# One feature row of four with stationary weights 128 columns wide, in the late by-feature units of a decoder layer

## The edit

`by_feature` gets a count of feature rows that take their weights whole: for those one matmul with a stationary operand of 128 columns stands in place of two with 64. The count is 1 in the paired units behind `LAST_PAST` (G 4 to 7), in both branches, the output units and the up units, 34 units in all; elsewhere it stays 0. The product is the same.

```diff
-            def by_feature(dst, n, moving, first, last):
+            def by_feature(dst, n, moving, first, last, whole_rows=0):
 
                 for k in range(4):
-                    for f in range(4):
+                    for f in range(whole_rows):
+                        ins = pe.matmul(dst[:, f, :], raw[SLOT[n]][:, 512 * k + P * f:512 * k + P * (f + 1)], moving(k),
+                                        start=first and k == 0 and f == 0, stop=last and k == 3, skip_group_check=True)
+                    for f in range(whole_rows, 4):
                         for side in range(2):
                             at = 512 * k + P * f + 64 * side
                             ins = pe.matmul(dst[64 * side:64 * side + 64, f, :], raw[SLOT[n]][:, at:at + 64], moving(k),
                                             start=first and k == 0 and f == 0, stop=last and k == 3, skip_group_check=True)
 # paired_unit
-                           half == 0, half == 1).then_inc(unit_done, 1)
+                           half == 0, half == 1, n > LAST_PAST).then_inc(unit_done, 1)
 # branch_unit
-                by_feature(per_query(bank_of(n), 4), n, moving, True, True).then_inc(unit_done, 1)
+                by_feature(per_query(bank_of(n), 4), n, moving, True, True, 1).then_inc(unit_done, 1)
 # out_unit and up_unit, alike: a last argument of 1
```

More of the change, by code:

```diff
@@ L1002, in out_unit @@
                 pe.wait_ge(merged_ready, half + 1)
-                by_feature(per_query(4 + i // 2, 4), n, lambda k: m[:, 4 * half + k, :], half == 0, half == 1).then_inc(unit_done, 1)
+                by_feature(per_query(4 + i // 2, 4), n, lambda k: m[:, 4 * half + k, :], half == 0, half == 1, 1).then_inc(unit_done, 1)
             def up_unit(n, i):
@@ L1011, in up_unit @@
                     pe.wait_ge(u_read, u - UP_BANKS + 1)
-                by_feature(per_query(u % UP_BANKS, 4), n, lambda k: h2T[:, 4 * half + k, :], half == 0, half == 1).then_inc(unit_done, 1)
+                by_feature(per_query(u % UP_BANKS, 4), n, lambda k: h2T[:, 4 * half + k, :], half == 0, half == 1, 1).then_inc(unit_done, 1)
             def down_unit(n, i):
```

## What the kernel has to compute

```python
h = rms_norm(x, pre_mix_norm)
attn_cols, hg_cols, gate_cols = split(h @ w_in)              # 1024 x 8704
y_attn = attention_branch(attn_cols, rel_bias)               # three dilations, merged
y_hgrn = hgrn2_branch(hg_cols, lbs, hgrn_norm)
gates = sigmoid(gate_cols).reshape(B, S, 2, 1024)
merged = gates[:, :, 0] * (y_attn @ w_branch_attn) + gates[:, :, 1] * (y_hgrn @ w_branch_hgrn)
x = x + rms_norm(merged @ w_out, post_mix_norm)
h = rms_norm(x, pre_ffn_norm)
u = h @ w_up                                                 # 1024 x 5632
c = conv_b + causal depthwise conv of width 3 over u
gate, val = split(c)
x = x + rms_norm((gelu(gate) * val) @ w_down, post_ffn_norm)
```

## The kernel as it stood

| what | value |
|---|---|
| median of 3 runs | 363.14 us (362.08 to 365.01) |
| profiled execution, its own time | 362.31 us |
| its span, slowest core (core 6) | 360.5 us (cores 350.7 to 360.5) |
| PE busy | 306.9 us, 85% of the span |
| PEld busy | 265.4 us, 74% |
| DVE / ACT / POOL busy | 45% / 23% / 7% |
| q1 (the loads) | 83.56 MB, 71.3% of 16 engines' span |
| q8 and q14 (instructions) | 36 and 7 packets, 0.59 and 0.06 MB |

### Profiler output for the unedited kernel

The page is one execution under the profiler, slowest core; times in us unless marked ns, Lnnn a source line. Parts: engine busy times, 40 slices in busy tenths (PEclk is TensorE's granted clock), DMA queues, the critical chain, the costliest instruction groups (busy, mean ns, idle before and its releaser), DMA issues.

```text
span 360.5 us, 10108 instructions; the slowest of 8 cores (350.7 to 360.5 us)
## 1 busy us (share of the span) xinstructions
PE 306.9 (85%) x4572; PEld 265.4 (74%) x4572; DVE 163.8 (45%) x306; ACT 82.7 (23%) x130; POOL 23.8 (7%) x31
## 2 busy tenths in 40 slices
PE   0397999999999999999988699964779789988992
PEld 0285899988889898898888678854669568765950
DVE  1667599704662327655722025120041663444334
ACT  0890115150020209021911025000000212001011
POOL 0043327000000010000000100000000000000000
PEclk9998899999999999999999969989869988888886
DMA  7999026973824977586869999799999999999000
GB/s 120 328 321 330 12 101 103 238 219 135 257 95 152 294 270 221 169 293 225 267 222 345 306 338 320 229 305 326 333 341 315 341 325 334 337 318 338 37 2 30
DMA packets 13035, 86.45 MB, mean 240 GB/s; under 512 B 1678, under 2 KB 1806, under 8 KB 3392
## 3 DMA queue, kind: packets, MB, share of 16 engines
q1 hardware_dynamic: 12080, 83.56, 71.3%
q0 software_dynamic: 768, 2.13, 3.0%
q10 hardware_dynamic: 144, 0.11, 0.2%
HBM read 85.51 MB, written 0.28 MB: 238 GB/s over the span
## 4 chain that ended last, share of the span: by engine, by line
PE 76%; issue 7%; DVE 7%; ACT 4%; DMA 4%; SPq 1%; POOL 0%; DVEq 0%; ACTq 0%; POOLq 0%
PE ps L904 28%; PE ps L875 9%; PE ps L877 9%; PE ps L876 9%; PE ps L1022 6%; PE ps L1131 5%; DMA x_raw<-in_xT 4%; PE ps L994 2%; ACT S L561 2%; PE ps L1051 1%; DVE w_lo L611 1%; DVE x_sum L634 1%; ACT x_sq L506 1%; PE ps L1107 1%; ACT xw_hi L500 1%
## 5 line engine op out<-in xcount | busy, mean ns | idle before, releaser
L875 PE MATMUL ps<-xw_hi,w_hi 128*128 128x512 f32 (+1 forms) x128 | 49.1, 384 | 16.6 <-DVE w_lo L625 15.0
L904 PEld LDWEIGHTS ps<-h2T,raw 128*64 128x64 f32 x1408 | 52.6, 157 | 13.5 <-issue 13.3
L904 PE MATMUL ps<-h2T,raw 128*64 128x66 f32 x1408 | 53.6, 244 | 7.6 <-issue 6.5
L876 PE MATMUL ps<-xw_lo,w_hi 128*128 128x512 f32 (+1 forms) x128 | 48.0, 375 | 0.0
L877 PE MATMUL ps<-xw_hi,w_lo 128*128 128x512 f32 (+1 forms) x128 | 47.9, 374 | 0.0
L875 PEld LDWEIGHTS ps<-xw_hi,w_hi 128*128 128x128 f32 x128 | 25.4, 198 | 21.4 <-issue 15.7
L904 PE MATMUL ps<-xq,raw 128*64 128x66 f32 x1152 | 36.6, 223 | 1.1 <-issue 1.1
L904 PEld LDWEIGHTS ps<-xq,raw 128*64 128x64 f32 x1152 | 34.8, 137 | 3.3 <-issue 3.3
L611 DVE TENSOR_TENSOR w_lo<-raw,w_hi 128x2048 fp32r<-128x2048 f32 (+1 forms) x12 | 26.4, 2203 | 7.9 <-ACT w_hi L493 7.6
L877 PEld LDWEIGHTS ps<-xw_hi,w_lo 128*128 128x128 f32 x128 | 25.3, 198 | 4.2
L876 PEld LDWEIGHTS ps<-xw_lo,w_hi 128*128 128x128 f32 x128 | 25.5, 199 | 4.0
(11 more groups left out here) (171 smaller groups left out, 361.3 us busy)
## 6 DMA issues: line engine op xcount, KB each, us to landing
raw<-in_stream SPq DMA_DIRECT2D x74, 1024.0 KB, 9.4
x_raw<-in_xT SPq DMA_DIRECT2D x4, 512.0 KB, 12.0
XR<-in_xr SPq DMA_DIRECT2D x1, 2048.0 KB, 11.7
raw<-in_stream SPq DMA_DIRECT2D x2, 512.0 KB, 12.1
table<-lines_scratch POOLq DMA_DIRECT2D x8, 128.0 KB, 8.0
table<-lines_scratch POOLq DMA_DIRECT2D x4, 194.0 KB, 6.3
con<-in_consts SPq DMA_DIRECT2D x1, 338.5 KB, 14.6
w_ffn<-in_ffn POOLq DMA_DIRECT2D x1, 264.0 KB, 9.4
```

Of the source, the lines that this page charges most:

```text
L875: pe.matmul(dst, w[0], mv[0], start=first and i == 0, stop=False)
L876: pe.matmul(dst, w[0], mv[1], start=False, stop=False)
L904: ins = pe.matmul(dst[64 * side:64 * side + 64, f, :], raw[SLOT[n]][:, at:at + 64], moving(k), start=first and k == 0 and f == 0, stop=las ...
```

## Timing with the edit

The edit cost 12.9% of the run time.

The changed kernel takes 407.96 us (407.4 to 411.42, 4 runs) against 362.61 us in the same session; the ratio is 1.1285, 95% interval 1.1236 to 1.1335. It is 45 us slower, where 361 us was forecast. Executions in which the cores of one die ran longer and at a lower clock than the other's are left out of every comparison, which leaves one execution each of the kernels of experiments 2 and 3.

The account below looks back on a forecast made before the run. Behind the mix of tokens TensorE sets the end, often stopped by late instructions. Terms -3.0 + 1.0 + 1.5 + 2.4 - 3.0, about -1 us, and another 1 us from the clock gave 361 us, range 354 to 369.

Parts of the forecast that it names:

- A wide row costs 2 x 0.111 in place of 4 x 0.031: 34 by-feature units: each wide row adds 0.10 us of array time, 0.4 us per unit, some 14 us in all.
- the lighter loaded array: Up stage: TensorE may be granted more clock than 0.81, taken as another 1 us saved.
- The stops of TensorE without a releaser: Before the by-feature line: 18.8 us idle, read as instructions arriving late, one block per about 127 records.
- The strongest way to the other side: By-feature units: stops do not shrink, 14 us stays less about 2 x 1.5, about 373 us; slower by over 1% had 0.24.

Follow-up runs that it names:

- experiments 2 and 3: Against the changed kernel: all four feature rows wide in the 34 units, 425.6 us; the wide row only in the 18 late up units, 373.57 us.

## Review

### Why the prediction was wrong

**The outcome and its main cause.** The kernel went from 362.6 to 408.0 us. A change between the 64-wide and the 128-wide form of the stationary weights costs TensorE 0.08 to 0.13 us, and the changed kernel makes eight of them in every unit (1 MB of weights: four row blocks, each of one wide matmul and six half-width ones). The stretched units add 1.45 us each at full clock, and in the middle of the kernel they go with a granted clock that stays at half for 41 to 78 us. With the very same matmuls and only two changes of width per unit (the four wide ones first) the kernel took 357.9 us, ratio 0.9883 to the kernel before, and with four changes about 374 us. The unit's time at full clock, where a float32 matmul leaves two records:

| changes of width per unit | unit, us | above 2.43 | per change |
|---|---|---|---|
| 8 (as changed) | 3.47 | 1.04 | 0.13 |
| 4 | 2.88 | 0.45 | 0.11 |
| 2 | 2.59 | 0.16 | 0.08 |

2.43 us is 8 wide records at 0.110 and 48 half records at 0.0323 (from the unit with 2 changes, 1.55 / 48). The kernel before, 64 half records, took 2.02 us. The Trainium skill, "TensorEngine Tiling (Array Packing)", section Key Properties, states that changing the tiling mode drains TensorE, and excepts a mere change of tile. The trace agrees: the halves, which alternate between two tiles, run at 0.032 us a record, and the time beyond the records' own grows with the number of changes of width.

**The step that failed: "A wide row costs 2 x 0.111 in place of 4 x 0.031: 0.10 us more, 0.4 us per unit, some 14 us over 34 units."** The 0.111 us was taken from a row of wide matmuls that followed each other, and it is right for such a row: with all four rows wide the record took 7.09 / 64 = 0.111 us. The Trainium skill, "TensorE: Matmul & The Clock Gate", section LDWEIGHTS, lets the time of a load go with the columns of the stationary operand; by its formula an estimate for 128 columns is 107 ns. At full clock the wide records follow each other 4 ns above that; at a granted clock of 0.50 it is 0.206 us, and there the measurement decides. But a wide row between halves cost (3.47 - 2.02) / 4 = 0.36 us more, which is 49 us over 34 units at full clock, in place of 14. The changes of width stood in the sum at nothing. The price of an operation was read from a place where its neighbours were of its own kind.

**The clock, a second miss.** The prediction gave the lighter loaded array 1 us back. In the up stage, with a down unit behind each pair, the slowest core had 0.81 before and has 1.00 after. That the lighter load did it is not shown, and it was worth little: in the kernel before, two other cores had 1.00 there throughout and took 7.35 and 7.50 us for a pair with its down unit, against 7.45 on the slowest core. But in the stretch from the second branch units to the second up pair the clock stayed at 0.50, the 1.2 GHz level, from 243.6 to 322 us on the slowest core: 78 us. One more core spent 78 us at that level, and the other six 41 to 44 us, from the first up pair on. A row block takes 1.48 us there against 0.87 at full clock, so by an estimate from these two figures those 78 us hold 78 x 0.87 / 1.48 = 46 us of work, and the low level takes about 32 us. Before the clock fell, TensorE had waited for VectorE, for the mixed values or for the residual's norm. The kernel before falls there too, and comes back sooner. With the wide row in these 10 units alone the kernel took 388.4 us; in the 18 late up units alone 373.6 us, with no stretch at 0.50 longer than 14 us. The time at 0.50 goes with the length of a unit:

| kernel (one execution of each) | unit, us | longest stretch at 0.50, by core |
|---|---|---|
| before | 2.02 | 7 to 14 us |
| wide row, 2 changes per unit | 2.59 | 3 to 10 us |
| wide row, 4 changes | 2.88 | 10 to 38 us |
| wide row, 8 changes (as changed) | 3.47 | 41 to 78 us |
| all four rows wide (the execution of 433.0 us) | 3.54 | 48 to 109 us |

Where the growth of the slowest core lies:

| stretch, slowest core of each | before | after | growth |
|---|---|---|---|
| mix of tokens starts | 209.6 us | 214.3 us | 4.7 |
| first down unit starts | 284.6 | 318.6 | 29.3 more |
| last down unit starts | 349.0 | 395.2 | 12.2 more |

**What held.** The stops of TensorE without a releaser were seen rightly as instructions arriving late, and as time that longer execution would fill. In the kernel before, each of the eleven stops of 0.6 us or more that the chain of waits has on the slowest core behind 190 us ends shortly after a 16 KB packet of the instruction queue q8 has landed: 1.1 to 1.5 us after it in ten of them, 0.8 us in one. The longest, from 249.3 us, ends at 253.3, and its packet had landed at 252.0. After the change 18.8 us of stops before the by-feature line are down to 0.9. That is why the up stage lost less than its units: a pair with its down unit was 2 x 2.02 + 1.72 = 5.76 us of execution at full clock (6.47 at the 0.81 of the slowest core) and took 7.45 us; it is now 2 x 3.47 + 1.72 = 8.66 us of execution and takes 8.65. So 2.90 us more of execution cost 1.2 us a pair, 11 us over nine. And with the wide rows first, where a unit's real cost is 2.59 - 2.02 = 0.57 us more, near the 0.4 that was forecast, the kernel's 357.9 us lies beside the forecast 361.

**The strongest way to the other side** was put at 373 us, with stops that do not shrink. The stops shrank; the loss came from elsewhere, and over the forecast of 361 it was four times as large (47 us against 12).

**What stays open.** What it takes for the clock to return is not settled. The kernel with all rows wide has no change of width within a unit and stayed at 0.50 as well, so the changes of width are not needed for it; that they bring it on by making the units long fits all five rows of the table above, but is argued. Nothing was run that kept the units long and the clock high in that stretch. Nor is it explained why a change of width costs more where there are more of them.

### What to carry to other kernels

Keep matmuls of one stationary width together: if wide and half-width tiles must share a unit, do all of one and then all of the other, since order alone was worth 50 us here. Take an operation's price from a place with the neighbours that it will have, or count the borders between unlike forms and price them by themselves. Where TensorE stops without a releaser every so many instructions, look whether an instruction packet lands before it goes on; fewer and longer matmuls then cost less than their own time. Where TensorE runs on after a wait with short matmuls, look at the granted clock of that stretch on every core before weighing anything else: in the changed kernel PE was busy 10.00 of 10 us at 0.50 and at 1.00 alike.

### What the runs showed of the hardware

- Two 64-wide halves that write partitions 0 to 63 and 64 to 127 are much cheaper than one 128-wide matmul for 66 float32 columns: 4 x 0.032 = 0.13 us against 2 x 0.111 = 0.22 us.
- A change of stationary width costs 0.08 to 0.13 us at full clock: 0.08 with two changes per unit, 0.11 with four, 0.13 with eight.
- TensorE, busy for 75.8 of the 80 us from 240 to 320, stayed at a granted clock of 0.50 for 78 us. In the changed kernel the clock came back as the first down unit (512 moving columns) ran: that unit took 3.41 us, the second 1.72. But such matmuls are not needed for it: with the wide row in the ten middle units alone it was back at 313 us, and the first down unit started at 316.6.
- The cores differ: with one program, and the same work, two cores of one die spent 41 us and 78 us at that level, and their spans were 383.7 and 402.4 us.
- Instructions come in packets of 16 KB (q8: 36 packets, 0.59 MB), and TensorE can outrun them. In the kernel before it stood still about once in 127 matmul records and as many weight loads, and went on 1.1 to 1.5 us after the next packet had landed; with its own matmuls longer the stops were gone.
- A clock of 0.81 in place of 1.00 cost nearly nothing where the instructions set the pace: 7.45 us for two up units and a down unit, against 7.35 and 7.50 on two cores at 1.00.
